# Attention logits from three products of rounded parts, in a decoder trunk

## The edit

The logits become three products: rounded query times rounded key, rounded query times the rest of the key, the rest of the query times rounded key. GpSimd rounds query and key of a pair (`qk_high`), VectorE takes the rests (`k_low`, `q_low`) in the place of the query and key themselves. Rounded parts have two buffers, so GpSimd is at most two pairs ahead; the rests are made one pair ahead, after the mask of block 0 and of block 2. The pair 0 rests are made just ahead of VectorE's attention loop.

```diff
+        q_lo = fixed("q_lo", [P, 8, S], F32R, at=q_at)
+        k_lo = fixed("k_lo", [P, 8, S], F32R, at=k_at)
...
+        q_hi = att("q_hi", [P, 2, S], F32R)
+        k_hi = att("k_hi", [P, 2, S], F32R)
...
             if u >= 2:
                 pe.wait_ge(sem("nmax_made"), 2 * u - 2)
-            for a in range(2):
-                lanes = slice(DH * a, DH * a + DH)
-                last = nc.tensor.matmul(ps[:, 2 * (u % 2) + a, 0:n], q_t[lanes, i, b * P:(b + 1) * P],
-                                        k_t[lanes, i, 0:n], start=True, stop=True)
+            if b == 0:
+                pe.wait_ge(sem("qk_low"), 2 * i + 2)
+            blk = slice(b * P, (b + 1) * P)
+            qh, kh, ql, kl = q_hi[:, i % 2, :], k_hi[:, i % 2, :], q_lo[:, i, :], k_lo[:, i, :]
+            for q_, k_, first, end in ((qh, kh, True, False), (qh, kl, False, False), (ql, kh, False, True)):
+                for a in range(2):
+                    lanes = slice(DH * a, DH * a + DH)
+                    last = nc.tensor.matmul(ps[:, 2 * (u % 2) + a, 0:n], q_[lanes, blk], k_[lanes, 0:n],
+                                            start=first, stop=end)
             last.then_inc(sem("s_mm"), 1)
+
+        def qk_high(pool, i):
+            if i == 0:
+                pool.wait_ge(sem("proj_out"), AT_K + 8)
+            if i >= 2:
+                pool.wait_ge(sem("s_mm"), NB * (i - 1))
+            nc.gpsimd.tensor_copy(k_hi[:, i % 2, :], k_t[:, i, :]).then_inc(sem("qk_high"), 1)
+            nc.gpsimd.tensor_copy(q_hi[:, i % 2, :], q_t[:, i, :]).then_inc(sem("qk_high"), 1)
+
+        def k_low(dve, i):
+            dve.wait_ge(sem("qk_high"), 2 * i + 1)
+            nc.vector.tensor_tensor(k_lo[:, i, :], k_t[:, i, :], f32(k_hi[:, i % 2, :]), ALU.subtract)\
+                .then_inc(sem("qk_low"), 1)
+
+        def q_low(dve, i):
+            dve.wait_ge(sem("qk_high"), 2 * i + 2)
+            nc.vector.tensor_tensor(q_lo[:, i, :], q_t[:, i, :], f32(q_hi[:, i % 2, :]), ALU.subtract)\
+                .then_inc(sem("qk_low"), 1)
...
+            k_low(dve, 0)
+            q_low(dve, 0)
             for t in range(NU + 8):
                 if t < NU:
                     masked(t)
+                if t % NB == 0 and t // NB + 1 < AH // 2:
+                    k_low(dve, t // NB + 1)
+                if t % NB == 2 and t // NB + 1 < AH // 2:
+                    q_low(dve, t // NB + 1)
                 if 0 <= t - 2 < NU:
                     turned_out(dve, t - 2, 1)
...
+            qk_high(pool, 0)
+            qk_high(pool, 1)
             for s in range(4):
+                qk_high(pool, s + 2)
                 out_split(pool, nc.gpsimd, 2, Q_DSA_OUT, s)
             for s in range(4):
+                if s % 2 == 0:
+                    qk_high(pool, 6 + s // 2)
                 out_hi_pool(pool, Q_DSA_OUT + 1, s)
```

More of the change, by code:

```diff
@@ L260, in build_trunk @@
         s_m = att("s_m", [P, 2, 2, S])
-        gap_at = att.at
-        att.at += 8192
+        q_hi = att("q_hi", [P, 2, S], F32R)
+        k_hi = att("k_hi", [P, 2, S], F32R)
         p_t = att("p_t", [P, 2, 2, S])
```

## What the kernel has to compute

```python
q_lat = jnp.einsum('bqhd,hdc->bqhc', q_b, w_uk)
s = jnp.einsum('bqhc,bqkc->bqhk', q_lat, kv_sel).astype(jnp.float32) * (DSA_QK_DIM ** -0.5)
s = jnp.where(valid[:, :, None, :], s, -jnp.inf)
p = jax.nn.softmax(s, axis=-1).astype(kv_sel.dtype)
o_lat = jnp.einsum('bqhk,bqkc->bqhc', p, kv_sel)
o = jnp.einsum('bqhc,hcv->bqhv', o_lat, w_uv)
```

## Where the time went without the edit

| | |
|---|---|
| time, median of 3 | 1449.1 us (1448.85 to 1450.93) |
| profiled execution | 1449.69 us, its span 1447.3 us |
| busy TensorE, VectorE, ScalarE, GpSimd | 95%, 57%, 38%, 9% of the span |
| attention, one head pair (946.3 to 956.9 us) | 10.60 us: TensorE 10.07, VectorE 7.25, ScalarE 7.83, GpSimd 2.37 busy |
| granted TensorE clock in it | 1.00 |
| GpSimd's split of an output weight tile | 953.44 to 955.81 us in that pair, beside the subtraction of the output at 954.64 (1.72 us) |
| logit products on the chain of waits | 0.63 and 0.85 us a pair in 950 to 982 us; 0.63, 0.85 and 1.06 us in other pairs |

### Profiler output for the unedited kernel

The page is one execution under the profiler, slowest core; times in us unless marked ns, Lnnn a source line. Parts: engine busy times, 40 slices in busy tenths (PEclk is TensorE's granted clock), DMA queues, the critical chain, the costliest instruction groups (busy, mean ns, idle before and its releaser), DMA issues.

```text
span 1447.3 us, 18305 instructions
## 1 busy us (share of the span) xinstructions
PE 1374.9 (95%) x7119; PEld 1111.1 (77%) x7119; DVE 824.6 (57%) x1384; ACT 548.9 (38%) x1034; POOL 133.6 (9%) x147
## 2 busy tenths in 40 slices
PE   3899899989999999999999999999999999999998
PEld 3678787879788878887888865656788888888886
DVE  4977889447456555556465649766453233332335
ACT  3356442445352222221224645576262212221331
POOL 0002320005200000000000012021000000000000
PEclk9899999889999999999999999999999999999999
DMA  9554321110415555555532120000113322232321
GB/s 326 175 180 170 116 88 59 59 59 2 174 52 186 177 183 160 197 182 180 182 130 88 53 58 30 30 30 30 59 47 99 116 88 87 89 106 68 116 87 58
DMA packets 102854, 158.38 MB, mean 109 GB/s; under 512 B 9325, under 2 KB 74106, under 8 KB 102778
## 3 DMA queue, kind: packets, MB, share of 16 engines
q1 hardware_dynamic: 91898, 115.40, 24.3%
q0 software_dynamic: 10880, 41.95, 8.4%
HBM read 155.24 MB, written 2.10 MB: 109 GB/s over the span
## 4 chain that ended last, share of the span: by engine, by line
PE 84%; DVE 8%; ACT 4%; issue 2%; DMA 1%; SPq 0%; POOL 0%; DVEq 0%; POOLq 0%; ACTq 0%
PE ps L399 14%; PE ps L400 13%; PE ps L401 13%; PE ps L2018 4%; PE ps L2020 4%; PE ps L2019 4%; PE ps L749 3%; PE ps L751 3%; PE ps L750 3%; PE ps L727 2%; PE ps L2390 1%; DVE ada_acc L495 1%; PE ps L514 1%; PE ps L2077 1%; DVE tmp L1022 1%
## 5 line engine op out<-in xcount | busy, mean ns | idle before, releaser
L399 PE MATMUL ps<-h_hi,w_hi 128*128 128x512 f32 x912 | 366.3, 402 | 0.0
L400 PE MATMUL ps<-h_lo,w_hi 128*128 128x512 f32 x912 | 362.3, 397 | 0.0
L401 PE MATMUL ps<-h_hi,w_lo 128*128 128x512 f32 x912 | 362.0, 397 | 0.0
L383 DVE TENSOR_TENSOR w_lo<-raw,w_hi 128x1024 fp32r<-128x1024 f32 x172 | 210.8, 1231 | 238.6 <-ACT w_hi L377 238.0
L377 ACT ACTIVATE w_hi<-raw 128x1024 fp32r<-128x1024 f32 x180 | 188.2, 1050 | 146.4 <-PE ps L2020 142.9
L401 PEld LDWEIGHTS ps<-h_hi,w_lo 128*128 128x128 f32 x912 | 173.2, 190 | 41.0
L400 PEld LDWEIGHTS ps<-h_lo,w_hi 128*128 128x128 f32 x912 | 173.4, 190 | 39.9 <-issue 0.5
L399 PEld LDWEIGHTS ps<-h_hi,w_hi 128*128 128x128 f32 x912 | 173.4, 190 | 39.7 <-issue 0.5
L495 DVE SCALAR_TENSOR_TENSOR ada_acc<-ada_in,c_act,ada_acc 128x512 f32<-128x512 f32 x154 | 115.5, 750 | 4.1
L1882 ACT ACTIVATE g_hi<-tmp 128x512 fp32r<-128x512 f32 x44 | 27.8, 632 | 211.1 <-DVE tmp L1917 211.1
L2018 PE MATMUL ps<-w_hi,g_hi 128*128 128x512 f32 x256 | 101.6, 397 | 2.5 <-DVE w_lo L383 2.5
(11 more groups left out here) (383 smaller groups left out, 2098.7 us busy)
## 6 DMA issues: line engine op xcount, KB each, us to landing
raw<-in_ffn_w_in_dram SPq DMA_DIRECT2D x44, 1024.0 KB, 5.2
ada_in<-in_ada_w_dram POOLq DMA_DIRECT2D x40, 1024.0 KB, 5.8
raw<-in_ffn_w_out_dram SPq DMA_DIRECT2D x20, 1024.0 KB, 5.0
raw<-in_gdn_w_in_dram SPq DMA_DIRECT2D x16, 1024.0 KB, 5.8
ada_in<-in_ada_w_dram SPq DMA_DIRECT2D x4, 1024.0 KB, 9.3
x_t<-in_x_dram SPq DMA_DIRECT2D x2, 2048.0 KB, 9.7
early_slab<-in_ada_w_dram SPq DMA_DIRECT2D x4, 1024.0 KB, 14.1
raw<-in_gdn_w_out_dram SPq DMA_DIRECT2D x4, 1024.0 KB, 4.9
```

Source lines behind the costliest of these rows:

```text
L383: ops.tensor_tensor(lo, raw_tile(s, kc) if src is None else src, f32(hi), ALU.subtract).then_inc(lo_done, 1)
L399: nc.tensor.matmul(out_, hi[:, k, :], r_hi[:, k, :], start=k == 0, stop=False)
L400: nc.tensor.matmul(out_, hi[:, k, :], r_lo[:, k, :], start=False, stop=False)
L401: last = nc.tensor.matmul(out_, lo[:, k, :], r_hi[:, k, :], start=False, stop=k == kc - 1)
```

## Expected

Attention was taken as bound mostly by TensorE, with work for 10.07 of a head pair's 10.60 us. The terms -3 + 6 + 1.7 made about 5 us slower: 1454 us, range 1447.5 to 1464.

## On the chip

Run time went up by 0.56%.

The changed kernel took 1456.45 us (median of 7, 1454.01 to 1462.46), beside 1449.19 us for the kernel before on the same chip: ratio 1.0056, 95% interval 1.0043 to 1.0068. It is slower by 7.3 us. The profiled execution took 1454.01 us. Its value products ahead of the first logits ended 2.7 us earlier than in the trace of before, in stages that the change doesn't touch, so attention has to be compared by its own stretch and not by the span.

What follows compares the result with a forecast made beforehand.

Steps and rivals of the forecast that it cites:

- Six short products against two float32 products: TensorE's logits in attention: with two heads side by side, 0.9 us instead of 1.13 at 512 keys; together minus 3 us.
- The start: First logits of attention: they wait for the mask and two VectorE subtractions, until 927.7; plus 1.7 us.
- The key half ahead of the copy: VectorE's key subtraction before the probabilities copy TensorE waits for: 0.55 us in four pairs, 1.3 in three; plus 6 us.
- The query half: VectorE's query subtraction in attention: it sits ahead of a copy with slack; no cost was put in the sum.
- The strongest way to the other side: In attention heads overlap, VectorE's idle time takes all subtractions, only the start is lost: 1447 us, or 1446 if hidden.

## Afterwards

### Why the prediction was nearly right, and where it missed

The main cause of the measured outcome: VectorE takes the rests of key and query (what rounding leaves of them) just ahead of its copies of the probabilities, and TensorE waits for those copies. With only that order exchanged, the copy first and the rest behind it, the kernel took 1450.0 us instead of 1455.9, level with the kernel before (0.9999 of it, 0.9989 to 1.0008).

- **Six short products against two float32 products: forecast minus 3 us.** It held, with a smaller gain. With the three products a head, no rests made and only two pairs rounded, the kernel took 1447.1 us, 2.6 us less than before (0.9982, 0.9972 to 0.9993); in its trace the stretch from the first logits to the last is 2.0 us shorter. On the chain of waits, logits with 512 keys fell from 1.06 to 0.89 us. Six such products in turn, 0.23 us apart as the value products start, would take 1.4 us, so the two heads do run side by side. The Trainium skill, "TensorE: Matmul & The Clock Gate", section "Part 3: Packing small matmuls — row/col tiling", says that products on different row groups of the array run at the same time; the trace agrees.
- **The start: forecast plus 1.7 us.** It held: TensorE's first logits waited 1.72 us for mask and two subtractions.
- **The key half ahead of the copy: forecast plus 6 us, 1.3 in each of three pairs and 0.55 in each of four.** The mechanism held, and the term was too large. It is read from the kernel in whose TensorE waits products were put that nobody reads, as its clock stayed at 1.00, beside the kernel that makes no rests. From one pair's logits with 384 keys to the next pair's it took 11.21, 11.69, 11.68, 11.68 and 10.37 us, against 10.09, 10.53, 10.52, 10.53 and 10.08: 1.1 to 1.2 us more in four pairs, as GpSimd was held up in four and not in three, and 0.3 in the last. Of the other two that were counted, one rest cost 0.0 us (a pair of 9.03 us in the changed kernel, against 9.01), and the other has no copy behind it. That is 4.9 us. Two causes mix in the larger ones: in the first of them the rounded key comes late, as GpSimd is still at its weight split (0.84 us of waiting), and in all the subtraction takes 1.06 us beside GpSimd's next rounding instead of 0.69.
- **The query half "sits ahead of a copy with slack": this step failed.** It holds in the later pairs, and not in the first. There GpSimd rounds the third pair's parts at the same moment, the subtraction takes 1.12 us, the copy behind it is late, and TensorE waits 1.21 us. From the third to the fifth unit's logits it took 4.41 us, against 3.37 with no rests made: 1.0 us. Where GpSimd's rounding came later, in the kernel with unread products, the same subtraction took 0.69 us and TensorE did not wait for the copy.
- **The clock was not in the forecast at all.** The two traces of the changed kernel, and that of a kernel which makes the parts but keeps the float32 products, all with late copies, show the granted clock at 1.2 GHz inside attention for a while (once, four times, once). The traces of the kernel before, of the one without rests and of the one with the copies first never do. With unread products in TensorE's waits the clock stayed at 1.00, the kernel took 1455.1 us, and in six executions there was no time above 1460 us. So idle time that waits for VectorE seems to be paid a second time in some executions: the trace with four falls took 3.4 us longer from the first logits to the last than the trace with one. The executions above 1460 us are some 6 us behind the lower ones; between the two that were traced the difference is 6.9 us, and the other half of it lies outside that stretch.

Corrected sum for the kernel with unread products, in which the clock did not fall: -2.0 (the stretch of the logits with no rests made) + 1.7 + 0.7 (the first pair, with the added products) + 4.9 = 5.3 us, beside the 5.0 that it lost (1455.1 against 1450.1; 3.0 to 6.8 by its interval). The changed kernel has the 1.0 us of the query half in place of the 0.7, and the clock; it lost 6.1 us in one comparison of medians and 7.3 in the other. That the forecast of 5 us came near is partly luck: the cost of the key half and the gain of the products were each put about 1 us too high, which cancels, while the missed wait and the clock were put at nothing.

The strongest way to the other side, with only the start lost, adds up to 1447.8 us and not 1447. The kernel with the copies first comes nearest to it, at 1450.0.

### What to carry to other kernels

When work is handed to an engine that isn't the busiest, its place in that engine's order decides. Behind the copies for which TensorE waits, the same subtractions made the stretch of the logits 0.7 us longer than with none (77.1 against 76.4 us, one trace each); ahead of them the kernel took 5.9 us more. VectorE was busy for 58% of the span and still set the end. Look for the step after which that engine idles anyway, and for what GpSimd does at the same moment.

### What the runs showed of the hardware

- Six products of rounded parts on half the rows each took 0.89 us on the chain with 512 keys and 0.55 with 256, against 1.06 and 0.63 for two in float32 (kernel after and kernel before). With 128 keys they took 0.48, against 0.42 in float32 in the kernel that makes the parts and keeps the float32 products: there is no gain at that size.
- A VectorE subtraction of two SBUF tiles beside a GpSimd rounding took 1.06 to 1.12 us instead of 0.69, and the rounding 1.07 instead of 0.61 when it came second (932.35).
- The granted clock of TensorE fell from 2.4 to 1.2 GHz after waits of 1.0 to 1.7 us, but not after each of them: with the same waits it fell once in one trace and four times in another.
